# Identity and the first weights by halves at the start, broadcast comparisons in the router, and the residual added to the experts' sums on TensorE

### What does this kernel compute?

```python
h = h + short_conv_mixer(rms_norm(h, conv_norm_g[i]), conv_w_in[i], conv_w[i], conv_w_out[i])
...
g_idx = jnp.argmax(g_logits, axis=-1)                     # one of 8 groups
e_logits = jnp.take_along_axis(e_logits, g_idx[:, None, None], axis=1)[:, 0]
top_val, top_idx = lax.top_k(e_logits, TOP_K)             # two of its 8 experts
gate = g_w * jax.nn.softmax(top_val, axis=-1)
...
h = jax.nn.silu(xb @ w_gate[e]) * (xb @ w_up[e])          # 64 experts, 1024 -> 512
return h @ w_down[e]
...
h = h + y                                                 # the residual
return rms_norm(h, final_gain)
```

### What was edited?

- The identity and the exponent are loaded first, on ScalarE's queue; the first unit of weights comes in two halves ahead of the other constants, and is split by halves, with a wait of its own for each. GpSimd clears `zeros` at once, and TensorE makes products with it before and behind the first transposes.
- In the router, comparisons of several columns are one operation with broadcast operands; the ranks are kept one higher (compared with 1 to 32 instead of 0 to 31), which leaves one operation out; a selection matrix is two comparisons and two multiplications instead of eight operations of 32 columns.
- TensorE puts `h` into banks 4 to 7 by products with the identity while the router works, in place of products with zeros. At the end ScalarE squares the sums straight from PSUM (and forms the mean), and VectorE scales them from PSUM.

```diff
@@ -76,12 +76,13 @@
...
 _at = 0
-for _name, _n in (("ident", 128), ("iota", 64), ("before", 128), ("ones", 128), ("causal", 384),
+for _name, _n in (("ident", 128), ("half", 2), ("iota", 64), ("before", 128), ("ones", 128), ("causal", 384),
                   ("keep_f", 64), ("keep_b", 64), ("fold", 64), ("ax_cos", 64), ("ax_sin", 64),
-                  ("freq", 32), ("half", 2)):
+                  ("freq", 32)):
     CONST[_name] = (_at, _n)
...
 NCONST = _at
+N_EYE = CONST["iota"][0]
@@ -235,6 +236,22 @@
...
+    def first_hi(act):
+        half = UNIT // 2
+        act.wait_ge(s("first_half"), 16)
+        act.activation(w_split[:, 0, 0, 0:half], raw[:, 0, 0:half], ACT.Copy).then_inc(s("first_hi"), 1)
+        act.wait_ge(s("raw_full0"), 16)
+        act.activation(w_split[:, 0, 0, half:UNIT], raw[:, 0, half:UNIT], ACT.Copy).then_inc(s("hi_done"), 1)
+    def first_lo(dve):
+        half = UNIT // 2
+        dve.wait_ge(s("first_hi"), 1)
+        dve.tensor_tensor(w_split[:, 0, 1, 0:half], raw[:, 0, 0:half], w_split[:, 0, 0, 0:half].bitcast(F32), ALU.subtract)\
+            .then_inc(s("first_lo"), 1)
+        dve.wait_ge(s("hi_done"), 1)
+        dve.tensor_tensor(w_split[:, 0, 1, half:UNIT], raw[:, 0, half:UNIT], w_split[:, 0, 0, half:UNIT].bitcast(F32), ALU.subtract)\
+            .then_inc(s("raw_read"), 1)
     def unit_ready(pe, u, i=None):
@@ -254,13 +271,17 @@
...
-    def by_channel(pe, u, out_bank, x, i=None, ready=None):
-
-
-        unit_ready(pe, u, i)
+    def by_channel(pe, u, out_bank, x, i=None, ready=None, halves=False):
+        if halves:
+            pe.wait_ge(s("first_lo"), 1)
+        else:
+            unit_ready(pe, u, i)
         hi, lo = weights(u, KD, 256)
...
             for k in range(KD):
+                if halves and f == 0 and k == KD // 2:
+                    unit_ready(pe, u, i)
                 if ready is not None and f == 0 and k % 2 == 0:
@@ -530,9 +551,9 @@
...
         norm_pe(pe, "cv")
-        pe.wait_ge(s("zeros"), 1)
         pe.wait_ge(s("pcol"), 1)
         clear_acc(pe)
+        keep_busy(pe, 2, 4)
         for j in range(JC):
@@ -544,7 +565,9 @@
...
                     pe.wait_ge(s("cv_z"), j)
-                by_channel(pe, u + q, conv_bank(j, q), xT, ready="cvx_lo" if j == q == 0 else None)
+                by_channel(pe, u + q, conv_bank(j, q), xT, ready="cvx_lo" if j == q == 0 else None, halves=j == q == 0)
+            if j == 0:
+                pe.wait_ge(s("consts_loaded"), 16)
             if j == ROWS_AT:
@@ -559,7 +582,7 @@
...
         norm_act(act, "cv", lambda tt: (s(f"h_loaded{tt}"), 16))
-        split_hi(act, 0, size[0])
+        first_hi(act)
         act.wait_ge(s("pcol"), 1)
@@ -597,7 +620,7 @@
...
         dve.tensor_copy(pcol[:, 0:N_FIRST], bank(7, N_FIRST)).then_inc(s("pcol"), 1)
-        split_lo(dve, 0, size[0])
+        first_lo(dve)
         dve.wait_ge(s("pcol"), 1)
...
@@ -1751,6 +1775,18 @@
...
+    def sums(tt):
+        return ps[:, 4:8, BLK * tt:BLK * tt + BLK]
+    def by_part(x):
+        return x.rearrange("p (j n) -> p j n", j=QUAD)
+    def residual(pe, parts):
+        for j in parts:
+            for tt in range(TT):
+                pe.matmul(bank(4 + j, BLK, BLK * tt), ident, h[:, tt, BLK * j:BLK * j + BLK], start=tt == 0, stop=True, skip_group_check=True)
     def router_pe(pe):
@@ -1760,7 +1796,10 @@
...
         last.then_inc(s("rlogits"), 1)
-        keep_busy(pe, 16, 7)
+        residual(pe, (2, 3))
+        pe.wait_ge(s("gmax"), 1)
+        residual(pe, (0, 1))
+        keep_busy(pe, 4, 1)
         pe.wait_ge(s("choices"), 1)
@@ -1768,8 +1807,7 @@
...
         pe.matmul(bank(COUNT_BANK, NE), const("ones"), a1, start=False, stop=True, skip_group_check=True).then_inc(s("ranks"), 1)
-        for b in range(4, 8):
-            keep_busy(pe, 1, b)
+        keep_busy(pe, 6, 1)
@@ -1806,7 +1844,7 @@
...
         em = [wk(EM + 64 * tt, 64).rearrange("p (j g) -> p j g", g=NG) for tt in tiles]
-        one_group = [wk(TMP + 32 + 8 * tt, 8) for tt in tiles]
+        one_group = wk(TMP + 32, 16).rearrange("p (t g) -> p t g", t=TT)
@@ -1819,10 +1857,13 @@
...
         dve_step(dve, dve.tensor_copy(by_tile(24), top[:, :, 0:1]))
-        each(lambda tt: dve.tensor_scalar(one_group[tt], iota[:, 0:NG], by_tile(24)[:, tt, :], None, ALU.is_equal))
-
-        each(lambda tt: dve.tensor_tensor(em[tt], lg[:, tt, NG:72].rearrange("p (g j) -> p j g", g=NG),
-                                          one_group[tt][:, None, :].broadcast_to([P, EPG, NG]), ALU.mult))
+        dve_step(dve, dve.tensor_tensor(one_group, iota[:, None, 0:NG].broadcast_to([P, TT, NG]), by_tile(24).broadcast_to([P, TT, NG]),
+                                        ALU.is_equal))
+        for tt in tiles:
+            last = dve.tensor_tensor(em[tt], lg[:, tt, NG:72].rearrange("p (g j) -> p j g", g=NG),
+                                     one_group[:, tt, None, :].broadcast_to([P, EPG, NG]), ALU.mult)
+        dve_step(dve, last)
         dve_step(dve, dve.tensor_reduce(el, wk(EM, 128).rearrange("p (j g) -> p j g", g=NG), AX, ALU.add))
@@ -1830,11 +1871,9 @@
...
                                                ALU.mult, ALU.add))
-        for c in range(2):
-            for tt in tiles:
-                last = dve.tensor_scalar(wk(ONE + 128 * tt + 64 * c, 64), iota, by_tile(28 + c)[:, tt, :], None, ALU.is_equal)
-        dve_step(dve, last)
         ones = wk(ONE, 256).rearrange("p (t c n) -> p t c n", t=TT, c=2)
+        dve_step(dve, dve.tensor_tensor(ones, iota[:, None, None, :].broadcast_to([P, TT, 2, NE]),
+                                        by_tile(28, 2)[:, :, :, None].broadcast_to([P, TT, 2, NE]), ALU.is_equal))
         chosen = wk(AA, 128)
@@ -1842,8 +1881,7 @@
...
         dve.wait_ge(s("ranks"), 1)
-        dve_step(dve, dve.scalar_tensor_tensor(wk(EM, 128), bank(RANK_BANK, 128), 1.0, chosen, ALU.add, ALU.mult))
-        dve_step(dve, dve.tensor_scalar(wk(RANK, 128), wk(EM, 128), -1.0, None, ALU.add))
+        dve_step(dve, dve.scalar_tensor_tensor(wk(RANK, 128), bank(RANK_BANK, 128), 1.0, chosen, ALU.add, ALU.mult))
...
@@ -2192,16 +2230,20 @@
...
             for tt in range(TT):
-                for one in range(QUAD):
-                    last = dve.tensor_scalar(sel[:, tt, CAP * one:CAP * one + CAP], const("iota")[:, 0:CAP], column(RANK, e + one, tt),
-                                             small[:, N2 + tt:N2 + tt + 1], ALU.is_equal, ALU.mult)
+                chosen = dve.tensor_tensor(sel[:, tt, :].rearrange("p (j m) -> p j m", j=QUAD),
+                                           const("iota")[:, None, 1:CAP + 1].broadcast_to([P, QUAD, CAP]),
+                                           column(RANK, e, tt, QUAD)[:, :, None].broadcast_to([P, QUAD, CAP]), ALU.is_equal)
+            chosen.then_inc(s("chosen"), 1)
+            dve.wait_ge(s("chosen"), quad + 1)
+            for tt in range(TT):
+                last = dve.tensor_scalar(sel[:, tt, :], sel[:, tt, :], small[:, N2 + tt:N2 + tt + 1], None, ALU.mult)
             last.then_inc(s("sel"), 1)
...
                 last = dve.tensor_scalar(wk(TSEL + 256 * par + P * tt, P).rearrange("p (j m) -> p j m", j=QUAD),
-                                         const("iota")[:, None, 0:CAP].broadcast_to([P, QUAD, CAP]), column(RANK, e, tt), column(GATE, e, tt),
+                                         const("iota")[:, None, 1:CAP + 1].broadcast_to([P, QUAD, CAP]), column(RANK, e, tt), column(GATE, e, tt),
                                          ALU.is_equal, ALU.mult)
@@ -2246,22 +2288,27 @@
...
-        return rounds(dve, one_round)
-
-    def end_dve(dve, n):
-        dve.wait_ge(s("combined"), n + 1)
-        for tt in range(TT):
-            acc = ps[:, 4:8, BLK * tt:BLK * tt + BLK]
-            row = h[:, tt, :].rearrange("p (b c) -> p b c", b=QUAD)
-            dve.tensor_tensor(row, row, acc, ALU.add).then_inc(s("summed"), 1)
+        rounds(dve, one_round)
+    def end_act(act, n):
+        act.wait_ge(s("combined"), n + 1)
+        for tt in range(TT):
+            act.activation(by_part(wk(SQ[0], D)), sums(tt), ACT.Square, scale=1.0 / 32, accum_out=small[:, tt:tt + 1]).then_inc(s("all_ssq"), 1)
+            act.wait_ge(*mark("end_ssq", tt + 1))
+            act.activation(small[:, 2 + tt:3 + tt], small[:, tt:tt + 1], ACT.Copy, bias=EPS).then_inc(s("all_mean"), 1)
+    def end_pool(pool):
+        for tt in range(TT):
+            pool.wait_ge(*mark("end_mean", tt + 1))
+            pool.tensor_tensor(small[:, 4 + tt:5 + tt], small[:, 2 + tt:3 + tt], const("half")[:, 0:1], ALU.pow).then_inc(s("all_rstd"), 1)
+    def end_dve(dve):
         dve.wait_ge(s("rows_loaded"), 16)
-        for tt in range(TT):
-            tile_rstd_dve(dve, "end", tt, tt)
-            dve.scalar_tensor_tensor(h[:, tt, :], h[:, tt, :], small[:, 4 + tt:5 + tt], frow[:, :], ALU.mult, ALU.mult)\
+        dve.wait_ge(*mark("end_ssq", TT))
+        for tt in range(TT):
```

(33 more changed lines are left out.)

### Where does the old version spend its time?

The page is one execution under the profiler, slowest core; times in us unless marked ns, Lnnn a source line. Parts: engine busy times, 40 slices in busy tenths (PEclk is TensorE's granted clock), DMA queues, the critical chain, the costliest instruction groups (busy, mean ns, idle before and its releaser), DMA issues.

```text
span 1656.3 us, 30196 instructions
## 1 busy us (share of the span) xinstructions
PE 1332.2 (80%) x12954; PEld 1006.4 (61%) x12954; DVE 555.3 (34%) x980; ACT 442.7 (27%) x749; POOL 61.3 (4%) x83
## 2 busy tenths in 40 slices
PE   7999999999999999999676676666666676667665
PEld 7989999877999989776343343343344343334332
DVE  5675555766655578542010100100001001010001
ACT  4444333644434356522111011011011011101101
POOL 3000000001000016000000000000000000000000
PEclk9999999999999999999888988898889789888988
DMA  9545554433554544389999999999999999999996
GB/s 340 195 159 190 185 180 146 159 128 111 202 187 175 187 153 179 153 325 425 427 426 428 426 427 426 427 428 427 426 428 426 426 428 427 426 428 427 427 426 253
DMA packets 45555, 520.38 MB, mean 314 GB/s; under 512 B 5503, under 2 KB 5636, under 8 KB 7812
## 3 DMA queue, kind: packets, MB, share of 16 engines
q1 hardware_dynamic: 44352, 517.18, 76.7%
q0 software_dynamic: 1040, 1.52, 0.4%
q10 hardware_dynamic: 52, 0.02, 0.0%
HBM read 517.65 MB, written 1.05 MB: 313 GB/s over the span
## 4 chain that ended last, share of the span: by engine, by line
DMA 49%; PE 43%; DVE 5%; ACT 2%; issue 1%; SPq 0%; POOL 0%; POOLq 0%; DVEq 0%; ACTq 0%
DMA ring<-in_moe_units 42%; PE ps L248 11%; PE ps L250 11%; PE ps L249 11%; DMA x_slots<-in_moe_units 6%; PE ps L2019 3%; PE ps L2028 2%; DVE w_split L229 1%; PE ps L2062 1%; ACT w_split L225 1%; PE ps L255 1%; DMA ring<-in_conv_units 1%; DVE xT_lo L491 1%; PE ps L2042 0%; PE ps L411 0%
## 5 line engine op out<-in xcount | busy, mean ns | idle before, releaser
L248 PE MATMUL ps<-xT_hi,w_split 128*128 128x256 f32 x960 | 270.2, 281 | 3.6 <-DVE xT_lo L491 3.6
L229 DVE TENSOR_TENSOR w_split<-ring,w_split 128x2048 fp32r<-128x2048 f32 (+2 forms) x106 | 239.4, 2261 | 100.3 <-ACT w_split L225 99.1
L249 PE MATMUL ps<-xT_lo,w_split 128*128 128x256 f32 x960 | 268.7, 280 | 0.0
L250 PE MATMUL ps<-xT_hi,w_split 128*128 128x256 f32 x960 | 268.7, 280 | 0.0
L2216 DVE TENSOR_TENSOR work<-ps,work 128x128 f32<-128x128 f32 x64 | 18.7, 292 | 743.2 <-ACT work L2145 743.2
L2019 PE MATMUL ps<-ring,work 128*32 128x256 f32 x2464 | 176.4, 435 | 104.8 <-DMA ring<-in_moe_units 104.6
L225 ACT ACTIVATE w_split<-ring 128x2048 fp32r<-128x2048 f32 (+2 forms) x110 | 205.6, 1872 | 157.1 <-PE ps L250 153.1
L2019 PEld LDWEIGHTS ps<-ring,work 128*32 128x32 f32 x2464 | 82.7, 121 | 190.3 <-DMA ring<-in_moe_units 108.9
L248 PEld LDWEIGHTS ps<-xT_hi,w_split 128*128 128x128 f32 x960 | 181.0, 189 | 5.5 <-DVE w_split L229 2.3
L249 PEld LDWEIGHTS ps<-xT_lo,w_split 128*128 128x128 f32 x960 | 180.6, 188 | 0.9
L250 PEld LDWEIGHTS ps<-xT_hi,w_split 128*128 128x128 f32 x960 | 181.0, 189 | 0.0
(11 more groups left out here) (332 smaller groups left out, 1668.0 us busy)
## 6 DMA issues: line engine op xcount, KB each, us to landing
ring<-in_moe_units SPq DMA_DIRECT2D x114, 2048.0 KB, 46.7
work<-in_moe_units SPq DMA_DIRECT2D x38, 2048.0 KB, 46.7
x_slots<-in_moe_units SPq DMA_DIRECT2D x38, 2048.0 KB, 46.7
ring<-in_ffn_units SPq DMA_DIRECT2D x66, 1024.0 KB, 4.8
ring<-in_conv_units SPq DMA_DIRECT2D x16, 1024.0 KB, 9.1
ring<-in_win_units SPq DMA_DIRECT2D x9, 1024.0 KB, 4.8
ring<-in_wo_units SPq DMA_DIRECT2D x4, 1024.0 KB, 4.9
ring<-in_wout_units SPq DMA_DIRECT2D x4, 1024.0 KB, 4.8
```

What stands on the lines that cost most here:

```text
L229: dve.tensor_tensor(w_split[:, u % SPLIT, 1, 0:n], raw[:, u % RAW, 0:n], w_split[:, u % SPLIT, 0, 0:n].bitcast(F32), ALU.subtract).then_in ...
L248: pe.matmul(out_ap, stat_hi, mov_hi, start=first, stop=False, skip_group_check=True)
L249: pe.matmul(out_ap, stat_hi, mov_lo, start=False, stop=False, skip_group_check=True)
L250: return pe.matmul(out_ap, stat_lo, mov_hi, start=False, stop=last, skip_group_check=True)
```

### What were the times without the change?

| what | value |
|---|---|
| time, three runs | 1658.44, 1662.0, 1664.69 us, median 1662.0 |
| the profiled execution | 1658.08 us, span 1656.3 us, mean granted clock 0.93 |
| PE busy | 1332.2 us (80% of the span) |
| DVE, ACT, POOL busy | 555.3, 442.7, 61.3 us |
| DMA | 520.38 MB, mean 314 GB/s; 426 GB/s while the experts' weights stream |
| 15 to 20 us | PE clock 0.66, DMA share 1.03 |
| 730 to 740 us | PE clock 1.00, DMA share 0.90 |
| 740 to 745 us | PE clock 1.00, DMA share 0.32 |
| 745 to 750 us | PE clock 1.00, DMA share 0.92 |

### What happened to the run time?

Change in run time: -0.33%.

| what | before | after |
|---|---|---|
| median of 20 runs | 1660.0 us (1655.85 to 1667.53) | 1653.68 us (1651.1 to 1659.45) |
| ratio after / before | | 0.9967, 95% interval 0.9959 to 0.9975 |
| the profiled execution, its span | 1658.08 us, 1656.3 us | 1652.22 us, 1650.3 us |

The account below looks back on a forecast made before the run. TensorE was taken to bound the kernel to about 640 us, the experts' weights from 783 us, then a tail; 4.4 + 1.6 + 1.2 = 7.2 us, from 1662.0 to 1654.8 us, range 1650.5 to 1659.

Parts of the forecast that it names:

- the larger chance: Whole kernel: the chance of a time within 0.5%, put at 0.58, against 0.38 for faster and 0.04 for slower.
- The start: Kernel's start: constants first and splitting by halves bring TensorE's first product from 15.84 to 12.2 us; 4.4 us with clock share.
- unlikely way to a slower kernel: Zero products and late parameter rows hold the transposes, the stream meets slots not free, more TensorE work slows it: 1664 us.
- The clock: Products until 19.7 us run at half rate; added products on zeros may save up to 1.4 us, half counted.
- The router: Router: fewer comparisons and selection operations and no subtraction save 1.6 us before the experts.
- the stream of the weights follows in full: Between 739 and 746 us the DMA engines stand still about 4 us, so an earlier router brings the stream forward fully.
- The products with the identity: In the router: eight products of about 0.43 us fit where TensorE now waits for the choices.
- The tail: Kernel's end: the sum of 1.23 us goes, both squares of 1.25 us stand ahead of the outputs; 1.2 us saved.

### Why was the prediction right in sum and wrong in its terms?

The forecast was 1654.8 us and the measured time 1653.68 us, with the change within half a per cent, which was given the larger chance. That the time came so near is in part luck: the forecast started from 1662.0 us, the median of three runs, where twenty gave 1660.0. Of the gain, 7.2 us were forecast and 5.5 us measured (4.2 to 6.8).

What made the kernel faster is above all the earlier start. The first product comes 1.9 us earlier on the mean of the traces, and TensorE, which in the trace of before is busy for 611 of the 620 us from 20 to 640 us, carries that to the experts; with the rate behind the first product it is 2.8 us at the convolution's end. The router lets the experts begin 1.4 us earlier, and the tail is 0.5 us shorter. These sum to 4.7 us, inside the interval.

The stream of the experts' weights between the two gave nothing and took nothing. The last weights landed 902.63 us behind the experts' first product in the trace of before and 902.59 us in that of after. In the trace of after TensorE took them up 0.4 us late, where before it stood waiting for them, since its clock was at the lower level from 1632.7 to 1636.1 us. The last weights' products in the timelines, before (with a wait for the transfer) and then after (with none):

```profile
1643.76 1.07 PE L2028 MATMUL ps<-ring,work 128*32 128x256 f32 x16 [0.22 <-DMA ring<-in_moe_units]
```

```profile
1638.20 1.07 PE L2066 MATMUL ps<-ring,work 128*32 128x256 f32 x16
```

The 32 products ahead of them, from 1632.81 us on, took 3.53 us; in the trace of before the same 32 took 1.93 us. Over all eight executions the last weights landed after 902.6 to 902.7 us in five, two of them with the new router, and after 903.6 to 904.3 us in three, all with the new router. In those three single loads came late: with ScalarE's last wait changed, one landed 6.4 us behind the load ahead of it instead of 4.9, although it had been requested as early as before the change. Why is not shown.

By the times, with the start put back and the rest kept, the kernel was 0.22% faster than before (0.07 to 0.37%), which is 3.7 us of the 5.5, with 1.2 to 6.1 as its interval; with the start alone it was 0.03% faster (from 0.17% faster to 0.11% slower). On one chip, the old start took 2.5 us more than the new one without its products with zeros (0.7 to 4.5), where the convolution's end in the traces says 2.7. So the start's gain shows in the times too, but which share is the larger is not settled by them; the sizes come from the traces.

**The start, forecast 4.4 us, is the term that was mis-sized.** The first product was put at 12.2 us, since the normalization no longer waits for the large load of constants. It came at 13.21 us, and at 13.58 to 14.14 us in three other executions with this start. What the sum left out are the four products with zeros ahead of the transposes. They wait behind the product that turns the parameter rows, whose rows landed only at 6.6 us, and take 2.0 us at half rate, so that the transposes begin at 8.80 us although the first tile was ready at 7.56. The chain of waits after the change shows it:

```profile
1.80 4.77 DMA work<-in_conv_w
...
6.71 0.28 PE ps L535
6.99 2.00 PE ps L272 x4
9.00 2.15 PE ps L424 x10
...
13.21 0.36 PE ps L265
```

With the products with zeros left out, the transposes began at 7.64 us and the first product was at 12.34 us, the forecast to within 0.2 us. The prediction had named this delay only as part of an unlikely way to a slower kernel; it was in all four traces with these products, and cost 0.9 us against the one execution without them.

**The clock, counted at half of 1.4 us within the start.** In the trace of before TensorE's clock was at its lower level (1.2 GHz) from 16.2 to 19.6 us, behind 2.2 us in which TensorE stood idle, and the products then took 0.41 us instead of 0.28. It was right that this costs 1.4 us: the convolution ended 89.72 us behind its first product there and 88.35 us where the clock was full. On the mean of the traces the rate is worth 0.9 us, where 0.7 were counted. That the products with zeros save it is not borne out: in the one execution without them the clock was full too, and so it was with the old start put back. In all, two of three executions with the old start had the half rate and none of five with the new. What the new start does for certain is to leave TensorE idle for a shorter time ahead of the first product, 0 to 0.4 us (0.6 without the zeros) instead of 1.6 to 2.2; whether that keeps the clock up is not shown, as behind an idle time of 1.57 us the old start had the full clock once and the half clock once. The Trainium skill (TensorE: Matmul & The Clock Gate, the part on the HAM clock gate) says that the number of slow products at a kernel's start varies from one run of the same kernel to the next. Two executions of the old start agree: with the same slow transposes (3.67 us) ahead, the clock first rose at 13.55 us in one and at 19.05 us in the other. The first trace of before is another case, in which the clock had risen at 12.8 us and fell again.

**The router, forecast 1.6 us, was nearly right with 1.4.** VectorE's chain from its first operation to the end of the selection became 1.5 us shorter (8.22 to 6.72 us), and the experts' first product came 1.4 us sooner behind the router's first operation: 12.04 us before and 10.66 after, and 10.64 or 10.65 us in four other executions with this router. The forecast that the stream of the weights follows in full was right too: the DMA engines ran dry and stood still from 741.1 to 744.0 us, waiting for the first free slot, and after the change from 735.6 to 738.2 us. The products with the identity cost nothing, as forecast: they ended at 728.0 us, ahead of the ranks' products at 728.95. The six products with zeros behind the ranks cost about 0.1 us: the selection was done at 731.28 us and the gather's first product began at 731.56, and from the selection's end to the experts' first product it took 3.94 us instead of 3.82.

**The tail, forecast 1.2 us, gave 0.5 us.** VectorE's sum of 1.23 us went, as forecast, but the first square did not come sooner. It began 4.04 us behind the first product with the last weights before the change (at 1647.80 us) and 4.03 us behind it after; the 0.4 us that this pair of traces shows were saved behind the square. (On the mean of the traces the tail is 0.5 us shorter.) What was missed is that the work moved to an engine which has just come out of a branch. ScalarE runs through the branch for further rounds of the experts only behind its last copy of an expert's output, and was idle for 2.5 us behind that copy, until 1.3 us after the sums were complete. In the trace of before it was idle there for the same 2.52 us, but those ended just as VectorE's sum did, so they did not show. The copy and the square, before and then after:

```profile
1644.89 0.38 ACT L2151 ACTIVATE work<-ps 128x256 f32<-128x256 f32 x1 [3.68 <-PE ps L2028]
...
1647.80 1.06 ACT L368 ACTIVATE work<-h 128x1024 f32<-128x1024 f32 x1 [2.52 <-DVE h L2256]
```

```profile
1639.34 0.38 ACT L2189 ACTIVATE work<-ps 128x256 f32<-128x256 f32 x1 [2.55 <-PE ps L2066]
...
1642.23 1.02 ACT L2296 ACTIVATE work<-ps 128x1024 f32<-128x1024 f32 x1 [2.50 <-issue]
```

VectorE, which did the first step before, had been idle for 8.4 us ahead of its sum, time enough to have its own branch behind it. With the branch taken out of ScalarE alone, the first square began 0.06 us behind TensorE, and the tail was 10.90 us long instead of 12.13 (12.52 before). With the branch kept and only the register taken out of the wait, 1.1 us of the gap stayed. In the window from 1639.7 to 1642.3 us after the change the queues for instructions were the only ones that moved anything:

```profile
q8 instruction: 1, 0.02, 2.5%
q14 instruction: 1, 0.01, 1.3%
```

The same two transfers stand between the copy and the square in the trace of before; with the branch left out, the one of q14 is missing there.

The Trainium skill (Runtime: NRT & Kernel Launch, instruction fetch mechanics) states that a taken branch to a place outside what is buffered has to fetch it by DMA before work goes on. The transfers in that window agree with it; that the one of q14 is the fetch of ScalarE is argued from its place and its absence, not shown.

**What the times can't tell.** The parts are 0.5 to 2.8 us, and an interval of three rounds spans 5 us. Part of that spread is TensorE's clock in places that the change doesn't touch. Between the end of the second SwiGLU layer and that of the mixer, 131.1 us passed in the trace of before, 130.5 after, and 135.7 in the execution of the kernel without ScalarE's branch, whose clock was at its lower level for 13.7 us there. Each part has therefore to be read from a distance inside one execution: first product to convolution's end, router's first operation to experts' first product, last weights to end.

### What carries over to other kernels?

When work is moved to another engine to shorten a tail, look at what that engine does just before: a branch behind its last instruction costs its time as soon as that engine is the first to act, and it is invisible while another engine acts first. Here an idle time of 2.5 us had ended together with VectorE's sum before, and with the sum of 1.23 us gone the first square moved by 0.01 us. Products that are put in to keep TensorE busy belong behind the real work, or where it waits anyway; ahead of it, at half rate, four of them took 2.0 us of the path. A gain of 1 us in 1660 is to be measured as a distance between two events of one execution, and an event that can wait for an engine (a first product) is told apart from the landing it waits for.

### What did the runs show of the hardware?

The granted clock fell to half for stretches of 3.4 to 13.7 us, and not at the same places in executions of the same instructions: behind the first product in one trace of before, and not with the same start put back. The dearest cost 5 us in a dense stage, and one of 6.8 us over the gather made it 6.24 us instead of 3.84. In the second trace of before, the column of the granted clock shows full speed where the products ran at half rate; the record of the clock begins only at 19.05 us in that trace. Windows of that execution:

```profile
16.00:17.00 1.00, 0.89 (x4) 0.92 (x5) 1.00 (x3) 1.00 (x1) 1.00 (x3) 1.00 1.06 434
17.00:18.00 1.00, 1.00 (x7) 1.00 (x7) 1.00 (x4) 1.00 (x2) 1.00 (x3) 1.00 1.01 414
18.00:19.00 1.00, 1.00 (x6) 1.00 (x6) 1.00 (x2) 1.00 (x1) 1.00 (x2) 1.00 1.06 437
19.00:20.00 1.00, 1.00 (x11) 1.00 (x10) 1.00 (x1) 0.37 (x1) 1.00 (x3) 1.00 0.98 397
```

The clock's column (the third number from the end) says 1.00 in all four, but TensorE made 7 and 6 products in a microsecond from 17 to 19 us and 11 in the last. Ahead of the first record the number of products is the better clock.

The clock also fell to half over the gather in one of three executions with the old router, and in none of five with the new one. That execution had the new start alone, and the clock fell at 733.8 us, 1.6 us after a gap of 1.3 us in TensorE's work; with the new router TensorE had no such gap. That the new router saves this cost now and then would account for some of what lies between the sum of the parts and the measured 5.5 us; it wasn't tried.
